# Expert weights of a mixture-of-experts layer: the w_down loads of most experts issued on ScalarE's DMA queue, the rest on SyncE's

**Profiler page.** The page is one execution under the profiler, slowest core; times in us unless marked ns, Lnnn a source line. Parts: engine busy times, 40 slices in busy tenths (PEclk is TensorE's granted clock), DMA queues, the critical chain, the costliest instruction groups (busy, mean ns, idle before and its releaser), DMA issues.

```text
span 1201.8 us, 13907 instructions
## 1 busy us (share of the span) xinstructions
PE 1148.2 (96%) x5674; PEld 553.5 (46%) x5674; DVE 514.5 (43%) x982; ACT 254.6 (21%) x398; POOL 3.3 (0%) x13
## 2 busy tenths in 40 slices
PE   9999999999999999999999989999999999999994
PEld 8999999563333333333333323333333333333331
DVE  6788888663433222333233322322222222222236
ACT  4655645211111111111111111111111111111112
POOL 1000000000000000000000000000000000000000
PEclk9999999999999999999999999999999999999998
DMA  9865844858999999999999999999999999999994
GB/s 230 267 208 163 246 141 129 315 212 335 399 425 429 428 426 427 428 427 428 428 428 428 427 428 428 428 426 428 428 429 427 427 427 427 429 429 428 427 425 160
DMA packets 93276, 443.77 MB, mean 369 GB/s; under 512 B 7848, under 2 KB 65336, under 8 KB 67998
## 3 DMA queue, kind: packets, MB, share of 16 engines
q1 hardware_dynamic: 93038, 442.41, 91.1%
q10 hardware_dynamic: 176, 0.48, 0.1%
HBM read 441.34 MB, written 1.53 MB: 369 GB/s over the span
## 4 chain that ended last, share of the span: by engine, by line
PE 62%; DMA 29%; DVE 5%; ACT 1%; issue 1%; SPq 0%; DVEq 0%; POOL 0%; ACTq 0%; POOLq 0%
DMA ring<-in_w_gu 24%; PE PS L868 20%; PE PS L908 13%; PE PS L680 9%; PE PS L776 6%; DMA ring<-in_w_down 3%; PE PS L700 3%; PE PS L798 3%; PE PS L784 1%; DVE w_lo L1014 1%; DVE tiles L1057 1%; PE PS L791 1%; PE PS L948 1%; PE PS L831 1%; DMA raw<-in_w_in 1%
## 5 line engine op out<-in xcount | busy, mean ns | idle before, releaser
L868 PE MATMUL PS<-ring,mid 128*64 128x512 f32 x1920 | 423.2, 594 | 25.9 <-DMA ring<-in_w_gu 25.4
L868 PEld LDWEIGHTS PS<-ring,mid 128*64 128x64 f32 x1920 | 135.4, 137 | 306.9 <-issue 253.6
L908 PE MATMUL PS<-ring,mid 128*64 128x512 f32 x960 | 213.1, 595 | 0.0
L1323 DVE TENSOR_SCALAR PS<-PS 128x512 f32<-128x512 f32 x30 | 21.0, 699 | 359.9 <-PE PS L868 359.9
L680 PE MATMUL PS<-x_hi,w_hi 128*128 128x320 f32 x448 | 140.5, 314 | 2.1 <-ACT tiles L511 1.3
L680 PE MATMUL PS<-x_lo,w_hi 128*128 128x320 f32 x448 | 138.4, 309 | 0.0
L680 PE MATMUL PS<-x_hi,w_lo 128*128 128x320 f32 x448 | 138.4, 309 | 0.0
L1305 DVE TENSOR_TENSOR ys<-PS,ys 64x512 fp32r<-64x512 f32 x64 | 44.1, 689 | 194.0 <-ACT ys L585 185.5
L908 PEld LDWEIGHTS PS<-ring,mid 128*64 128x64 f32 x960 | 66.1, 137 | 130.1 <-issue 130.0
L1057 DVE SCALAR_TENSOR_TENSOR x_tok<-PS,gate,x_tok 128x1024 f32<-128x1024 f32 (+1 forms) x93 | 115.0, 1276 | 20.9 <-PE PS L798 20.9
L576 ACT ACTIVATE mid<-PS 128x512 f32<-128x512 f32 x30 | 17.9, 597 | 425.6 <-DVE PS L1323 425.6
(11 more groups left out here) (232 smaller groups left out, 724.2 us busy)
## 6 DMA issues: line engine op xcount, KB each, us to landing
ring<-in_w_gu SPq DMA_DIRECT2D x125, 2048.0 KB, 40.2
ring<-in_w_down SPq DMA_DIRECT2D x62, 2048.0 KB, 39.7
raw<-in_w_in SPq DMA_DIRECT2D x56, 512.0 KB, 5.7
ring<-in_w_gu SPq DMA_DIRECT2D x6, 1024.0 KB, 8.0
ring<-in_w_out SPq DMA_DIRECT2D x4, 1024.0 KB, 5.0
ring<-in_w_down SPq DMA_DIRECT2D x4, 1024.0 KB, 41.5
x_tok<-in_x_prompt SPq DMA_DIRECT2D x2, 512.0 KB, 4.7
out<-x SPq DMA_DIRECT2D x2, 512.0 KB, 2.7
```

Of the source, the lines that this page charges most:

```text
L868: last = mm(PS[64 * a:64 * a + 64, b, :], xgT[:, 2 * (u % 2) + j, u // 2, :], w[:, o:o + HALF], start=False, stop=(u == 3 and j == 1))
L908: last = mm(PS[64 * a:64 * a + 64, XB, :], hT[:, j, u, :], w[:, j * D + a * HALF:j * D + (a + 1) * HALF], start=(u == 0 and j == 0), stop= ...
L1323: dve.tensor_scalar(gm, gm, LIMIT, None, ALU.min).then_inc(gm_ok, 1)
```

**Starting point.**

| what | number |
|---|---|
| time, median of 3 runs | 1203.51 us (1203.21 to 1205.02) |
| profiled execution: its time, its span | 1203.53 us, 1201.8 us |
| PE busy | 1148.2 us, 96% |
| DVE, ACT, POOL busy | 514.5, 254.6, 3.3 us |
| moved by DMA | 443.77 MB, mean 369 GB/s |
| DMA queue of SyncE (q1) | 442.41 MB, 91.1% of 16 engines' span |
| DMA queue of ScalarE (q10) | 0.48 MB |
| loads of w_gu units, issue to landing | 125 of 2048 KB, median 40.2 us |
| loads of w_down units, issue to landing | 62 of 2048 KB, median 39.7 us |

**Task.**

```python
def expert_block(args):
    xb, e = args
    gu = xb @ w_gu[e] + b_gu[e]                       # w_gu[e]   1024 x 2048
    gate = jnp.minimum(gu[:, :D_FF], SWIGLU_LIMIT)
    up = jnp.clip(gu[:, D_FF:], -SWIGLU_LIMIT, SWIGLU_LIMIT)
    h = (up + 1.0) * (gate * jax.nn.sigmoid(SWIGLU_ALPHA * gate))
    return h @ w_down[e] + b_down[e]                  # w_down[e] 1024 x 1024
...
y = jax.ops.segment_sum(y_rows * row_w[:, None], row_tok, num_segments=t + 1)[:t]
```

**Change tried.** The w_down units of experts 2 to 13 and 17 to 29 (50 units) are issued by ScalarE, which has a DMA queue of its own. ScalarE issues both for expert i + 1 when it begins its part of expert i, each after the same count of `used` as before; the slots, the sizes and the semaphores on landing are the same. SyncE skips them and issues the rest.

```diff
+        def on_act(n):
+
+            e, u = placed(n)
+            return u >= 4 and (2 <= e < LOOP or LOOP + 3 <= e < NE - 2)
+
+        def down_rows(e, u):
+
+            return w_down[0, e, 4 * u * P:4 * (u + 1) * P, :].rearrange("a (p j) n -> p (a j) n", j=4)
...
             for n in range(SLOTS, UNITS * (LOOP + 2)):
+                if on_act(n):
+                    continue
                 sp.wait_ge(used, n - SLOTS + 1)
                 load_unit(n)
...
             for n in range(UNITS * (LOOP + 2), UNITS * NE - 2):
+                if on_act(n):
+                    continue
                 sp.wait_ge(used, n_more * (2 * UNITS) + (n - SLOTS + 1))
                 load_unit(n)
...
+            def load_down(e, it):
+
+                for u in range(2):
+                    n = UNITS * e + 4 + u
+                    act.wait_ge(used, 2 * UNITS * it + (n - SLOTS + 1))
+                    act.dma_start(ring[:, n % SLOTS, :].rearrange("p (j n) -> p j n", j=4), down_rows(ds(e, 1), u))\
+                       .then_inc(unit_in[n % SLOTS], 16)
+
             def one_expert(i, it):
 
+                if on_act(UNITS * (i + 1) + 4):
+                    load_down(i + 1, it)
                 act.wait_ge(gm_ok, 2 * it + (i + 1))
                 act.activation(th, gm, ACT.Tanh, scale=SW_ALPHA / 2).then_inc(th_ok, 1)
```

More of the change, by code:

```diff
@@ L324, in rows_of_unit @@
                     return 2, w_gu[0, e, 2 * u * P:2 * (u + 1) * P, :].rearrange("a (p j) n -> p (a j) n", j=2)
-                u -= 4
-                return 4, w_down[0, e, 4 * u * P:4 * (u + 1) * P, :].rearrange("a (p j) n -> p (a j) n", j=4)
+                return 4, down_rows(e, u - 4)
             def load_unit(n, e=None):
```

**Outcome.** The edit cost 0.68% of the run time.

The changed kernel took 1212.0 us (median of 6 runs, 1208.36 to 1215.19) beside 1203.36 us for the kernel before (median of 6 as well, 1203.01 to 1205.02). The ratio is 1.0068, with a 95% interval of 1.0051 to 1.0085. The profiled execution took 1211.98 us, its span is 1210.2 us, 8.4 us more than the span before. Lines 868, 908 and 936 of the kernel before are lines 890, 930 and 958 of the changed one, and 948 is 970.

What follows compares the result with a forecast made beforehand. The prediction took the rate at which weights arrive, 427 GB/s with full DMA engines, to bound the kernel. Only the order of service moves, no byte is removed, so 0 us on the path: 1203.5 us, range 1196 to 1211 us.

Steps and rivals of the forecast that it cites:

- what limits the kernel, and that the rate would not change: From 320 to 1170 us, weight arrival binds: DMA engines full at 426 to 428 GB/s; last byte at the same 427 GB/s.
- what moves: Order of service on the ring: w_down lands early, w_gu later; TensorE waits longer and sooner for w_gu, less for w_down.
- the last byte lands when it did: End of the loads: DMA engines stay busy while TensorE waits, so the same bytes at 427 GB/s finish at an unchanged time.
- the sum is 0 us on the path: Whole kernel: the changed order of loads adds 0 us, leaving 1203.5 us.
- The last two experts are all on SyncE's queue and keep the tail.: End of the kernel: the last two experts' loads all stay on SyncE's queue, so the tail is kept.
- The rival named in the forecast: Over 850 us of full DMA, two queues move 1% less: 8.5 us, giving 1212 us; chance of slower by over 0.2%: 0.29.

**Why the prediction was wrong: the end isn't set by the last byte alone.**

**The main cause.** With w_down on a queue of its own the loads arrive in another order than TensorE uses them. A w_gu unit that was needed near the end came 13.81 us later than before (1067.56 instead of 1053.75 us), and behind it TensorE had only the rest of expert 27 and experts 28 to 31 left in which to make that up. With w_down ahead of the last two w_gu units in SyncE's one queue for experts 24 to 29 alone, and nothing on ScalarE's queue, the kernel took 1211.08 us beside 1204.39. With the w_down units of all 25 experts but those six on the second queue it took 1203.84 us beside 1203.22; with those of only those six, 1213.15.

**Right: what limits the kernel, and that the rate would not change.** The forecast said that the DMA engines are full and that two queues move no more than one. They moved 425 to 428 GB/s from 320 to 1170 us with two queues, beside 426 to 428, and the last stretch with loads is the same (61 and 62 GB/s from 1180 to 1190 us). The Trainium skill, "DMA: Bandwidth & Descriptors", section "Issuing engines are not separate DMA queues", says that DMAs issued from several engines run on the same 16 DMA engines and interleave; the trace agrees, with the same GB/s from one queue and from two.

**Right: what moves.** It said that w_down would land early and w_gu late, and that TensorE would wait longer and sooner for w_gu. A w_down unit landed 16.7 us after its issue instead of 39.7, the longest wait grew from 1.3 to 4.0 us, and the first came near 532 us instead of 668. The waits for w_down, 0.8 us before, were gone. The Trainium skill, "DMA: Bandwidth & Descriptors", section "Queues, rings and completion order", has each DMA engine take turns between the queues that have work for it. The 16.7 us agree with that: a unit in the short queue does not wait for the long one.

**Wrong: "the last byte lands when it did", hence "the sum is 0 us on the path".** The first half is true. The conclusion needs that TensorE is as far when the last byte lands as it was before, and that was assumed because loads are outstanding while it waits. Each byte of w_down that comes early is a byte of w_gu that comes late, so at a wait TensorE is behind by what has overtaken: 13.81 us or 2.8 units here. It gains only 29.35 - 27.02 = 2.33 us an expert on the loads. While many experts are still to come this costs nothing, and six in order, with the two behind them, were enough (1203.84 us). The change leaves two experts in the old order at the end, too few: with 2.61 us for a lower clock there were 16.42 us of arrears at expert 28, 8.45 us at the last w_down unit, 8.4 us in the span.

**Wrong: "The last two experts are all on SyncE's queue and keep the tail."** They keep the order of their loads, not their start. Experts 30 and 31 began 11.8 and 9.4 us late and ran at TensorE's pace, with their weights already there.

**Left out: the clock.** TensorE had waited 3.95 us, and its granted clock was 0.50 from 1066.5 to 1072.5 us, the lower of its two levels, 1.2 GHz. The 16 matmuls behind that wait took 6.26 us instead of 3.65, a single one up to 1112 ns instead of 592 to 643, so 2.61 us of the sum come from the clock. In all the matmuls were busy for 1158.2 us instead of 1148.2, while the waits for weights stayed what they were (27.3 us, 28.1 before), so the total of the waits does not show the loss. The falls of the clock further ahead cost nothing: with experts 24 to 29 in the old order the clock was 0.97 from 800 to 1000 us too and the matmuls were busy 5.8 us longer, but TensorE waited 5.8 us less and the time was that of the kernel before. Nor is a fall of the clock behind the last wait needed for the loss: with the order changed in one queue for those six experts, the matmuls there took 3.65 us and the kernel was 6.7 us slower. The Trainium skill, "TensorE: Matmul & The Clock Gate", section "What's actually happening", has idleness take the engine from 2.4 down to 1.2 GHz; the trace agrees, with the granted clock of 0.50 behind a wait of 3.95 us.

**The rival named in the forecast came near by chance.** It gave 1212 us for a rate 1% lower. The time was 1212.0 us, the rate wasn't lower. The forecast had the right size on the slow side under a mechanism that did not happen, and the range ended at 1211 us.

**What to carry to other kernels.**

When loads limit a kernel and are used in a fixed order, one queue in that order is worth keeping: a second queue added no rate here, and it let loads that were needed later pass those that were needed first. Don't stop at the total of the bytes; ask how far the consumer is behind when the last load lands, how much it can gain on the loads per step, and how many steps are left. The same disturbance was free in the first 19 experts and cost 9.9 us in the last six. And holding issues back costs where few loads are outstanding: there it left the DMA engines idle for the worth of 8 to 11 us of loading, and with transfers at their full rate from there to the end that was not made up.

**What the runs showed of the hardware that was not expected.**

Two queues did not change the rate: 427 to 428 GB/s over 100 us with one queue or two, in every stretch between 400 and 1100 us of every run.

The length of one wait did not decide whether the clock fell. In the changed kernel a wait of 2.76 us at 594 us was followed by 16 matmuls in 5.35 us (granted clock 0.50 from 595 to 598 us), and one of 3.14 us at 948 us by 16 in the usual 3.65 (granted clock 1.00 from 948 to 952 us). That, and where the last long wait falls, may be why the times of the changed kernel spread over 6.8 us (1208.36 to 1215.19) and those before over 2.0; this was not tried.
